# Down projection of a transformer layer on eight cores: fp32 weights split in two parts, or taken as they land in two column tiles

### What is the reference?

```python
def conv_ffn(h, w_up, conv_w, conv_b, w_down):
    gu = h @ w_up                                    # 2048 -> 2 * 5632
    gate = dwconv_centred(gu[..., :D_FF], conv_w, conv_b)
    return (jax.nn.silu(gate) * gu[..., D_FF:]) @ w_down   # 5632 -> 2048
...
    f = conv_ffn(modulate(x, mod, 3), w_up[layer], ffn_conv_w[layer], ffn_conv_b[layer], w_down[layer])
    x = layer_norm(ALPHA * x + mod[..., 5, :] * f, ln2_g[layer], ln2_b[layer])
```

### What was edited?

The down units are no longer split. ACT and DVE skip units from 104 on; POOL writes h as fp32 into `h_all`, and the copies and the difference of h are gone. PE waits for the slot's transfer itself. A unit is four plain fp32 matmuls, each with the 64 columns of h as stationary and 512 columns of the unit: output columns 0 to 1023 go to PSUM rows 0 to 63 of banks 0 and 1, columns 1024 to 2047 to rows 64 to 127 of the same banks, and the matmuls alternate between the two halves. The gate row is spread to that layout (`spread`, two matmuls, `gate2` half as wide). The join multiplies two banks instead of four, and four folds pick rows 0 to 63 or 64 to 127, in the order 0, 2, 1, 3 of the output's column ranges. The last unit is handled in one piece.

Some declarations of shapes and semaphores are left out here (`spread` becomes [4, 2, 128], `hh_ready` and `hl_ready` go), as is the call of `join_mixed()` in place of `join_parts(1, ...)`, which does for the first layer norm what it did.

```diff
@@ -179,6 +179,7 @@
 
 
 
+JOIN_ORDER = [0, 2, 1, 3]
 OUT_COLS = [slice(0, 512), slice(512, 1024), slice(1024, 1792), slice(1792, D)]
...
@@ -288,7 +289,7 @@
     dve_acc = [at(f"dve_acc{i}", [P, ADA], kb) for i, kb in enumerate((172, 28))]
     mod_row = [at("mod_row0", [4, 512], 203), at("mod_row1", [4, 512], 205)]
     mod_row5 = at("mod_row5", [4, 512], 148)
-    spread = at("spread_s", [4, 4, P], 150)
+    spread = at("spread_s", [4, 2, P], 150)
 
     xnat = at("xnat_s", [P, XN, TOK], 40)
     arow = at("arow", [ML_HEADS, 2, TOK], 52)
@@ -330,7 +331,7 @@
     s_hi = at("s_hi", [P, HI, D], 100, F32R)
     shift_r = at("shift_r", [NT, D], 28)
     res = at("res", [NT, D], 36)
-    gate2 = at("gate2", [P, D], 194)
+    gate2 = at("gate2", [P, D // 2], 194)
     nrm = at("nrm", [NT, D], 44)
     gate1 = at("gate1", [NT, D], 52)
     scale2 = at("scale2", [NT, D], 60)
@@ -345,17 +346,16 @@
     lmv = at("lmv", [NT, 2], 178)
     linv = at("linv", [NT, 2], 178.125)
     alpha_id = at("alpha_id", [NT, NT], 178.25)
-    h_st = at("h_st", [P, FC, 2 * OWN], 52, F32R)
+    h_all = at("h_all", [P, FC, OWN], 52)
     gsb = at("gsb", [NT, 2, 512], 76)
     usb = at("usb", [P, 2, 512], 80)
     conv = at("conv", [P, 4, OWN], 132)
     conv_b = at("conv_b", [P, 4, OWN], 133)
     conv_c = at("conv_c", [P, 4, OWN], 134)
     act_out = at("act_out", [P, 4, OWN], 135)
-    h = at("h", [P, 4, OWN], 136)
     gT = at("gT", [P, 4 * NT], 137)
     upT = at("upT", [P, 4, OWN], 138.125)
-    down_sb = at("down_sb", [P, D], 132)
+    down_sb = at("down_sb", [P, D // 2], 132)
 
     ps = stack.enter_context(nc.psum_tensor("ps", [P, 8, 512], F32))
     residual = ps[0:NT, 4:8, :].rearrange("p a b -> p (a b)")
...
@@ -430,7 +430,7 @@
 
     def pieces(n):
 
-        step = 512 if n in (KT - 1, NW - 1) else D
+        step = 512 if n == KT - 1 else D
         return [slice(c, c + step) for c in range(0, D, step)]
 
     def piece_count(n):
@@ -668,12 +668,7 @@
                 tt(conv[:], conv[:], conv_c[:], ALU.add).then_inc(fconv_ready, 1)
                 pool.wait_ge(fsilu_ready, j + 1)
                 pool.wait_ge(upT_kept, j + 1)
-                if j:
-                    pool.wait_ge(hl_ready, j)
-                tt(h[:], act_out[:], upT[:], ALU.mult).then_inc(h_ready, 1)
-                pool.wait_ge(hh_ready, j + 1)
-                tt(h_st[:, 4 * j:4 * j + 4, OWN:], h[:], h_st[:, 4 * j:4 * j + 4, 0:OWN].bitcast(F32), ALU.subtract)\
-                  .then_inc(hl_ready, 1)
+                tt(h_all[:, 4 * j:4 * j + 4, :], act_out[:], upT[:], ALU.mult).then_inc(h_ready, 1)
 
             pool.wait_ge(ln2_in, 32)
             pool.wait_ge(n_ready, 2)
@@ -965,12 +960,9 @@
                 act.wait_ge(fconv_ready, j + 1)
                 nc.scalar.activation(act_out[:], conv[:], ACT.Silu).then_inc(fsilu_ready, 1)
 
-            def hi_h(j):
-                act.wait_ge(h_ready, j + 1)
-                nc.scalar.activation(h_st[:, 4 * j:4 * j + 4, 0:OWN], h[:], ACT.Copy).then_inc(hh_ready, 1)
-
             for n in range(KT, NW - 2):
-                s_hi_part(n + 2)
+                if n + 2 < DOWN0:
+                    s_hi_part(n + 2)
                 j, s = divmod(n - GATE0, 8)
                 if n < DOWN0 and s == 3:
                     keep_gate(j)
@@ -983,11 +975,9 @@
                         keep_upT(j - 1)
                     elif s == 4:
                         silu_gate(j - 1)
-                    elif s == 6:
-                        hi_h(j - 1)
                 if n == DOWN0 + 24:
 
-                    for c in range(4):
+                    for c in range(2):
                         act.wait_ge(gate2_done, c + 1)
                         nc.scalar.activation(gate2[:, c * 512:(c + 1) * 512], ps[:, 4 + c, :], ACT.Copy).then_inc(gate2_kept, 1)
@@ -1366,16 +1356,34 @@
                 elif n == 5:
                     nc.vector.tensor_scalar(alpha_id[:], ident[0:NT, 0:NT], ALPHA, None, ALU.mult).then_inc(alpha_ready, 1)
 
-            def join_parts(which, dst, rows, gate, bank):
+            def gate_part(dst, rows, c, gate):
+                cols = slice(c * 512, (c + 1) * 512)
+                nc.vector.tensor_tensor(dst[:, cols], ps[0:rows, c, :], gate[:, cols], ALU.mult).then_inc(gated_ready, 1)
+
+            def join_mixed():
 
                 for c in range(5):
                     if c < 4:
-                        dve.wait_ge(*bank(c))
-                        cols = slice(c * 512, (c + 1) * 512)
-                        nc.vector.tensor_tensor(dst[:, cols], ps[0:rows, c, :], gate[:, cols], ALU.mult).then_inc(gated_ready, 1)
+                        if c < 3:
+                            dve.wait_ge(bank_done, c + 1)
+                        else:
+                            dve.wait_ge(unit_done, KT)
+                        gate_part(gate1, NT, c, gate1)
                     if c:
-                        dve.wait_ge(joined, 4 * (which - 1) + c)
+                        dve.wait_ge(joined, c)
                         last = nc.vector.bn_stats(lstat[:, c - 1, :], ps[0:NT, 4 + c - 1, :])
+                own_chain.after(last)
+                nc.vector.bn_aggr(lmv[:], lstat[:].rearrange("p a b -> p (a b)")).then_inc(lvar_ready, 1)
+
+            def join_down():
+
+                dve.wait_ge(bank_done, 4)
+                gate_part(down_sb, P, 0, gate2)
+                dve.wait_ge(unit_done, NW)
+                gate_part(down_sb, P, 1, gate2)
+                for i, c in enumerate(JOIN_ORDER):
+                    dve.wait_ge(joined, 4 + i + 1)
+                    last = nc.vector.bn_stats(lstat[:, c, :], ps[0:NT, 4 + c, :])
                 own_chain.after(last)
                 nc.vector.bn_aggr(lmv[:], lstat[:].rearrange("p a b -> p (a b)")).then_inc(lvar_ready, 1)
...
@@ -1414,15 +1422,16 @@
                   .then_inc(x1_kept, 1)
             s_lo_part(KT + 1)
             for n in range(KT, NW - 2):
-                s_lo_part(n + 2)
+                if n + 2 < DOWN0:
+                    s_lo_part(n + 2)
                 if n == DOWN0 + 14:
                     dve.wait_ge(pool_summed, 4)
                     dve.wait_ge(fold_in, 96)
                     nc.vector.tensor_tensor(mod_row5[:], ps[0:4, 7, :], mod_row5[:], ALU.add).then_inc(row5_ready, 1)
 
             dve.wait_ge(ln2_in, 32)
-            dve.wait_ge(gate2_kept, 4)
-            join_parts(2, down_sb, P, gate2, lambda c: (bank_done, 3 + c + 1) if c < 3 else (unit_done, NW))
+            dve.wait_ge(gate2_kept, 2)
+            join_down()
             affine(nrm, residual, 2, OUT_COLS[:3], gain_r, shift_r, out_ready)
 
         @block.tensor
@@ -1916,8 +1925,16 @@
                 if f == 0:
                     pe.wait_ge(gate_kept, CT)
                     pe.wait_ge(up_kept, CT)
-                pe.wait_ge(hl_ready, f // 4 + 1)
-                row_unit(n, [(h_st[:, f, :], s_hi[:, n % HI]), (h_st[:, f, 0:OWN], ring_lo[SLOT_OF[n]])], f == 0, f == FC - 1)
+                pe.wait_ge(h_ready, f // 4 + 1)
+                pe.wait_ge(ring_in[SLOT_OF[n]], 16 * SLOT_FILL[n])
+                for c in range(2):
+                    for r in range(2):
+                        cols = slice((2 * r + c) * 512, (2 * r + c + 1) * 512)
+                        mm = nc.tensor.matmul(ps[r * OWN:(r + 1) * OWN, c, :], h_all[:, f, :], ring[SLOT_OF[n]][:, cols],
+                                              start=(f == 0), stop=(f == FC - 1))
+                    if f == FC - 1 and c == 0:
+                        mm.then_inc(bank_done, 1)
+                mm.then_inc(unit_done, 1)
 
             for n in range(KT, NW):
                 (mlp_unit if n < DOWN0 else down_unit)(n)
@@ -1932,13 +1949,13 @@
                     pe.wait_ge(row5_ready, 1)
                     pe.wait_ge(gT_kept, CT)
                     pe.wait_ge(upT_kept, CT)
-                    for c in range(4):
+                    for c in range(2):
                         nc.tensor.matmul(ps[:, 4 + c, :], spread[:, c, :], mod_row5[:], start=True, stop=True)\
                           .then_inc(gate2_done, 1)
                 if n == NW - 4:
 
                     pe.wait_ge(x1a_ready, 1)
-                    pe.wait_ge(gate2_kept, 4)
+                    pe.wait_ge(gate2_kept, 2)
                     for c in range(4):
                         nc.tensor.matmul(ps[0:NT, 4 + c, :], alpha_id[:], nrm[:, c * 512:(c + 1) * 512], start=True, stop=False)
                 if n == DOWN0 + 12:
@@ -1948,9 +1965,11 @@
                     for i in (2, 3):
                         sum_rows(7, pool_acc[i - 2], i - 2, pool_summed)
 
-            for c in range(4):
-                pe.wait_ge(gated_ready, 4 + c + 1)
-                nc.tensor.matmul(ps[0:NT, 4 + c, :], fold[:, 0:NT], down_sb[:, c * 512:(c + 1) * 512], start=False,
+            for c in JOIN_ORDER:
+                r, b = divmod(c, 2)
+                pe.wait_ge(gated_ready, 4 + b + 1)
+                half = slice(r * OWN, (r + 1) * OWN)
```

(13 more changed lines are left out.)

### Where does the old version spend its time?

One profiled execution on the slowest core, in us unless ns is written; L12 is line 12 of the kernel. 1 busy time (PEld: TensorE's weight loads), 2 busy tenths in 40 slices (PEclk: granted clock), 3 DMA queues, 4 the chain that ended last, 5 costly groups with the idle time before them and its releaser, 6 DMA issues.

```text
span 1170.0 us, 13395 instructions; the slowest of 8 cores (1151.9 to 1170.0 us)
## 1 busy us (share of the span) xinstructions
PE 1000.7 (86%) x4548; PEld 645.1 (55%) x4548; DVE 776.2 (66%) x604; ACT 457.8 (39%) x448; POOL 530.2 (45%) x288
## 2 busy tenths in 40 slices
PE   5989979979789989989889978788889998878875
PEld 0111178867688777366678644455555555544442
DVE  0022233977478899687675587787888878777776
ACT  0022222133111111332222344357777677766662
POOL 0000077843878678868840072225654665440000
PEclk9889979989899999986678878789999999999898
DMA  8889877846688686696258896479999999999991
GB/s 269 293 288 313 288 234 266 267 145 212 213 277 286 238 284 227 245 311 253 90 153 289 257 280 234 180 261 338 345 338 334 338 341 344 342 339 338 342 366 37
DMA packets 60419, 315.78 MB, mean 270 GB/s; under 512 B 7217, under 2 KB 7861, under 8 KB 36015
## 3 DMA queue, kind: packets, MB, share of 16 engines
q1 hardware_dynamic: 44223, 256.19, 64.4%
q0 software_dynamic: 9216, 33.56, 8.9%
q10 hardware_dynamic: 6912, 25.17, 6.3%
HBM read 314.26 MB, written 0.57 MB: 269 GB/s over the span
## 4 chain that ended last, share of the span: by engine, by line
PE 47%; DMA 19%; DVE 19%; issue 8%; ACT 5%; DVEq 0%; ACTq 0%; SPq 0%; POOLq 0%; POOL 0%
PE ps L1820 15%; DVE ring_lo L1325 8%; DMA ring<-stream 8%; PE ps L1448 7%; DMA wada<-ada 5%; PE ps L1473 5%; DMA raw<-z_w 4%; ACT s_hi L908 3%; DVE dve_acc L1102 3%; PE ps L1804 3%; PE ps L1472 2%; PE ps L1487 2%; DMA dve_w<-ada 2%; DVE w_lo L1015 1%; PE ps L1539 1%
## 5 line engine op out<-in xcount | busy, mean ns | idle before, releaser
L1325 DVE TENSOR_TENSOR ring_lo<-ring,s_hi 128x2048 fp32r<-128x2048 f32 (+1 forms) x154 | 363.7, 2391 | 90.1 <-ACT s_hi L908 89.9
L908 ACT ACTIVATE s_hi<-ring 128x2048 fp32r<-128x2048 f32 (+1 forms) x154 | 282.0, 1845 | 131.3 <-PE ps L1820 91.3
L631 POOL TENSOR_TENSOR pool_acc<-pool_acc,pool_w 128x1024 f32<-128x1024 f32 x60 | 167.4, 2790 | 9.0 <-POOL pool_w L628 0.5
L1820 PE MATMUL ps<-s_hi,x_st 128*128 128x512 f32 (+1 forms) x352 | 142.4, 410 | 33.3 <-DVE ring_lo L1325 33.1
L628 POOL TENSOR_TENSOR pool_w<-pool_w,cT_s 128x1024 f32<-128x1024 f32 x60 | 129.7, 2161 | 22.5 <-DMA pool_w<-ada 20.9
L1448 PE MATMUL ps<-wada,cT_s 128*2 128x512 f32 x256 | 120.3, 631 | 22.6 <-DMA wada<-ada 22.6
L1820 PE MATMUL ps<-ring_lo,x_st 128*64 128x512 f32 (+1 forms) x352 | 136.6, 398 | 0.0
L608 POOL DMA_DIRECT2D pool_w<-ada x64 | 38.2, 597 | 209.5 <-PE ps L1435 145.9
L1102 DVE SCALAR_TENSOR_TENSOR dve_acc<-dve_w,cT_s,dve_acc 128x1024 f32<-128x1024 f32 x45 | 108.3, 2406 | 5.1 <-DMA dve_w<-ada 3.2
L1820 PEld LDWEIGHTS ps<-s_hi,x_st 128*128 128x128 f32 (+1 forms) x352 | 57.9, 164 | 80.5 <-issue 53.5
L1820 PE MATMUL ps<-s_hi,h_st 128*128 128x512 f32 x176 | 74.7, 424 | 27.4 <-DVE ring_lo L1325 25.6
(11 more groups left out here) (271 smaller groups left out, 1888.4 us busy)
## 6 DMA issues: line engine op xcount, KB each, us to landing
ring<-stream SPq DMA_DIRECT2D x148, 1024.0 KB, 13.9
wada<-ada SPq DMA_DIRECT2D x32, 1024.0 KB, 10.7
pool_w<-ada POOLq DMA_DIRECT2D x64, 512.0 KB, 5.2
raw<-z_w SPq DMA_DIRECT2D x56, 512.0 KB, 6.2
dve_w<-ada ACTq DMA_DIRECT2D x48, 512.0 KB, 5.3
late_w<-ada SPq DMA_DIRECT2D x16, 512.0 KB, 9.5
wv<-w_v SPq DMA_DIRECT2D x16, 512.0 KB, 5.2
xT_s<-xT SPq DMA_DIRECT2D x4, 1536.0 KB, 12.9
```

What stands on the lines that cost most here:

```text
L631: nc.gpsimd.tensor_tensor(acc[:], acc[:], pool_w[:, k % 2, :], ALU.add).then_inc(pool_own, 1)
L908: nc.scalar.activation(s_hi[:, n % HI, cols], ring[SLOT_OF[n]][:, cols], ACT.Copy).then_inc(s_hi_ready, 1)
L1325: nc.vector.tensor_tensor(ring_lo[SLOT_OF[n]][:, cols], ring[SLOT_OF[n]][:, cols], s_hi[:, n % HI, cols].bitcast(F32), ALU.subtract).then_ ...
L1820: mm = nc.tensor.matmul(dst[0:rows, :], lhs, w[:, cols], start=first and p == 0, stop=last and p == len(stationary) - 1)
```

### What were the times without the change?

| what | value |
|---|---|
| time of the kernel, 3 runs | 1166.3, 1168.35, 1175.28 us, median 1168.35 |
| profiled execution: span of its slowest core (5) | 1170.0 us |
| other cores | 1151.9 to 1169.6 us |
| PE busy | 1000.7 us, 86% |
| DVE busy | 776.2 us, 66% |
| ACT busy | 457.8 us, 39% |
| POOL busy | 530.2 us, 45% |
| DMA, mean over the span | 270 GB/s, 315.78 MB |

### Faster or slower?

The edit hardly moved the run time (-0.44%).

| | median | runs |
|---|---|---|
| before | 1168.35 us | 13, 1164.93 to 1192.66 |
| after | 1163.55 us | 13, 1159.23 to 1190.25 |

The ratio of after to before is 0.9956 with a 95% interval of 0.9938 to 0.9975, that is 5.1 us less (2.9 to 7.2). Forecast were 6.1 us less and a time of 1162.3. The largest runs on both sides are disturbed ones in which the cores of a die fall behind; the ratio is taken without them.

A forecast was written before the change was run, and what follows sets the result against it. The prediction took the saturated DMA to bound the down stage, so only the end of the stream counted: the aggregate moves from 1157.86 to 1151.75, and 1168.35 less 6.1 gives 1162.3 us. The 8 in 10 range was 1154 to 1171.

The forecast's parts named there:

- The DMA sets the pace of the stage: Down stage: DMA busy 99 to 100%, 3.08 us per unit; PE, ACT and DVE need less, so cheaper units gain nothing.
- A unit of 1.72 us: PE's four matmuls per down unit: lower bound 1.72 us with both array halves at once, taken; upper bound 3.44 in turn.
- 4.5 us of split off the path, 0.6 for the last units: End of stream: unit 144's split goes, 4.5 us; PE's 144 falls from 2.08 to 1.8, 145 to 147 from 5.52 to 5.16.
- The landing of 147 well ahead of PE: End of stream: 147 lands by 1144.2, three us or a little less before its matmuls, so they do not wait for DMA.
- part (3): Last four units on PE: 144 ends at 1138.6, residual matmuls at 1142.0, 145 to 147 at 1147.2, against 1152.32 before.
- The join: From PE's end to the aggregate: first product hidden, four folds of 0.86 us, aggregate at 1151.75; before, the join took 5.5 us.
- the case that I had given as 0.5 us sooner: In the join: if folds on rows 0 to 63 and 64 to 127 run together, DVE's four statistics bind, 0.5 us sooner.
- The sum: Whole kernel: aggregate at 1151.75 instead of 1157.86, 6.1 us less, so 1162.3 us.
- Rival B: Down stage: tiles do not run together, a unit takes 3.44 us and PE bounds the stage; 27.3 us later, 1195.7; 14%.
- Rival C: Down stage: weight loads do not pass under the other half's matmuls, 4.56 us per unit, about 1245 us; 3%.
- Rival E: Down stage: without the split's memory traffic the DMA gets faster; bound 27 us, half of it 13 us more, 1149; 6%.
- Rival D: No difference: slowest core slow for another reason, or PE's last four units meet a lower clock; 1168 to 1169 us; 7%.

The follow-up runs named there:

- x6: Kernel before with transfers for only the first 5 of 44 down units, the others reusing those slots (wrong weights): 1153.66 us.
- x7: Changed kernel with transfers for only the first 5 of 44 down units, the others rereading those slots (wrong weights): 1130.95 us.
- x3b: Second run of the changed kernel with ACT's copies and DVE's subtractions of 40 down units put back beside PE, unused: ratio to before 0.9944.
- x1: Changed kernel with all four matmuls of a down unit on one tile, output rows 0 to 63 of banks 0 to 3: ratio to before 1.0312.
- x2: Changed kernel with both matmuls of the first array half issued before both of the second, not alternating: ratio to before 0.9968.
- x4: Changed kernel with the four matmuls of alpha times the residual issued after down unit 28 instead of after unit 144: ratio to before 0.9964.
- x0b_after: Changed kernel unaltered, run a second time as a yardstick: ratio to before 0.9942.
- x3: First run of the changed kernel with ACT's copies and DVE's subtractions of 40 down units put back beside PE, unused: ratio to before 0.9973.
- x0: Changed kernel unaltered, run the first time as a yardstick: ratio to before 0.9952.
- x5: Kernel before with the four matmuls of alpha times the residual issued after down unit 28 instead of after unit 144: ratio to before 0.9978.
- x8: Changed kernel with the four folds of the join in the order 0, 1, 2, 3 instead of 0, 2, 1, 3: 1169.29 us in one run.

### Why was the prediction right, and where it was not?

- **The DMA sets the pace of the stage.** Right: 99% and 340 GB/s in both kernels; without transfers both are shorter (x6, x7), and the split put back beside costs nothing (x3b).
- **A unit of 1.72 us.** Right, and of the two bounds the upper one is x1's. The reason I gave, that each record finds a partner even if nothing is reordered, turned out not to be the limit: PE pairs them in the other order too (x2).
- **4.5 us of split off the path, 0.6 for the last units.** Nearly right: from the landing of 144 to the end of PE 1141.64 - 1130.69 = 10.95 us against 10.5 forecast. Each of PE's three pieces in the chain (1.94, 3.58 and 5.30 us) is 0.14 longer than its term (1.8, 3.44 and 5.16), as these had no latency of a last record or change of kind in them. So this part saved 4.7 us and not 5.1.
- **The landing of 147 well ahead of PE.** This step of part (3) failed in its size. I wrote three microseconds or a little less before the matmuls of 147 start, and my own figures gave 1.3: with PE done at 1147.2 and 1.72 us for the unit, they start at 1145.5, and 147 had landed by 1144.2; three microseconds lie between the landing and the end of the unit. Measured are 1.27 us on the slowest core, and x4 moved 3.44 us away and got 1.3. It did not show in the sum, since PE was still the later of the two.
- **The join.** 4.55 us were forecast from the end of PE to the aggregate, 1145.47 - 1141.64 = 3.8 were measured, because the folds run in pairs (2.04 us for four) and DVE binds: the case that I had given as 0.5 us sooner, and it was 0.7.
- **The sum.** 6.1 forecast, 6.4 in the trace, 5.1 in time with an interval that holds both. That the trace comes within 0.3 us is in part luck: PE's part gave 0.4 less than forecast and the join 0.7 more.
- **Rival B** happened in x1, and its price was too low: 27.3 against 36 us in time and 33.6 in the stage (172.2 against 138.6). From the first down matmul to the aggregate are 172.1 us on x1's slowest core, 164.6 by the forecast, 7.5 too few. 1.7 of it are the spread matmuls, four again in that layout; 1.1 the longer join (5.7 us from the end of PE's last down record to the aggregate, 4.6 by the forecast); 2.2 the turning of the last gate and up sums (the two short groups shown, 1.1 us each), left out of my sum; 1.7 the clock, which was 0.94 in the window shown, for the same records take 164.7 us on cores 2 and 6, which kept the full clock, and 166.4 on this one. The last 0.8 I can't place. The 1.1 us that PE waits for ACT's copy of the up sums come before the first down matmul and are no part of it. A stage bound by the DMA feels none of these, a stage bound by PE all of them.
- **Rival C** is excluded by the pairs of loads in the timeline of after. **Rival E** too: 340.5 GB/s before and 342.2 after between 1030 and 1100 us, means of the eight cores, and 338.0 with the split's traffic put back (x3b) beside 337.9 without it (x0b_after). Its bound, the pace of the last units for all 44, rested on a rate that core 5 had only from about the time at which its neighbour's stream ran out (last section). **Rival D** did not occur as the forecast had it; the lower clock in x3 shows what 0.81 costs behind the start of unit 144, 2.4 us (17.05 against 14.65).

### What carries over to other kernels?

Work taken off engines that wait for a saturated DMA was worth here only what follows the last transfers. Read the chain of waits from the last landing to the end, cost that stretch alone, and check before moving something out of it how far off the next bound is. For plain fp32 with 64 output rows, two column tiles halve PE's time, and it takes both: on one tile the same matmuls would have made this kernel 3% slower. And when two profiles are compared, measure between two events inside of them, since here the stages ahead of the change moved by as much as the change itself.

### What did the runs show of the hardware that I had not expected?

- Matmuls on two column tiles start together whatever the order they are issued in (1.94 us for a unit in both orders), but their signals come as if in program order (the join 0.9 us longer in x2).
- Matmuls on rows 0 to 63 and on rows 64 to 127, into different banks, pair as well: 2.04 us for four folds, 2.88 when two of the four run alone.
- Besides its full and its half level the granted clock stood at 0.81 on cores 2 to 5 through most of x3's down stage, with records 0.52 us apart, while cores 0, 1, 6 and 7 had 1.00. The Trainium skill ("TensorE: Matmul & The Clock Gate", Part 1, the peak-current limiter) has a limit of 13/16 that takes a whole die; the level agrees, but here two cores of each die had it and two did not.
- The rate of 393 to 448 GB/s at the end of core 5's stream is not one of every core's last units. In the kernel before, core 3 ends its stream first (last packet at 1128.5 us) and reaches it in single slices only; its neighbour core 2 (last packet at 1138.8) holds it from 1125.8 on, when core 3's rate falls. Rates in 40 slices, of core 3 in 1105:1130 and of core 2 in 1110:1145:

```profile
GB/s 341 341 354 301 315 367 288 328 288 380 328 406 367 341 315 406 328 341 315 315 328 380 301 288 328 328 328 315 236 288 288 262 131 66 0 0 26 0 0 26
```

```profile
GB/s 272 393 365 365 300 300 356 346 337 384 318 318 346 356 337 356 356 346 421 440 449 440 412 412 421 375 300 309 262 75 9 9 9 0 0 0 0 19 0 0
```

The traces of before, after, x0, x0b, x2, x3, x3b, x4, x5 and x8 have 14 cases in which one core of a pair (0 and 1, 2 and 3, 4 and 5, 6 and 7) ended its stream over 9 us after the other. The later core moved 349 to 413 GB/s (median 401) from the other's last packet to 2.5 us before its own, and 335 to 358 in the 15 us ahead of that; no core that ended first was above 336 in the 5 us that end 2.5 us before its last packet. That looks like a limit which the two cores share. It is read from traces alone, with each core's time counted from its own start; no run tested it. The last two units land 2.4 to 2.7 us apart on every core of these ten traces, with the higher rate or without, so x4's 2.44 us are no sign of it.
